# Convolution instructions moved from before a softmax to behind it and between attention steps

## What was changed

Of VectorE's convolution steps 21 to 28 the first four stay ahead of the compressed softmax. Steps 25 to 27 go behind it, between the splits of units 14 and 15, where steps 29 and 30 stood. Step 28 and all later ones go between the attention steps: one step each in attention steps 0 to 3, two each in 4 to 6, and the last one in 7. TensorE's dummy products between the compressed scores and the transposes of their softmax (`keep_warm`) go from 24 to 14. The arithmetic is the same.

```diff
             split_lo(13)
-            conv_steps(21, 24)
-            conv_steps(24, 29)
+            conv_steps(21, 25)
             dve.wait_ge(kv_ps, 2)
...
             split_lo(14)
-            conv_steps(29, CONV_W)
+            conv_steps(25, 28)
             split_lo(15)
...
                 if m < 6:
                     att_scores(m + 2)
-                conv_steps(CONV_W + m, CONV_W + m + 1)
-                if m == LATE - 1:
+                conv_steps(28 + m + max(m - 4, 0), 29 + m + max(m - 3, 0))
+                if m == 7:
                     ch.wait()
                     v.tensor_copy(st[:, 61:62], yT[:, 2, 0:1]).then_inc(conv_vec, 1)
                 att_out(m)
...
             last.then_inc(sc_ps, 1)
-            keep_warm(24)
+            keep_warm(14)
             pe.wait_ge(pc_sb, 1)
```

## The computation

```python
def mixer_nsa_conv(u, ...):                 # 256 tokens, 1024 wide
    q, kv, g, glu = split(u @ w_in)
    kc, vc = compress_blocks(...)           # 15 compressed keys and values
    p_c = masked_softmax(q @ kc * scale)    # compressed attention, 8 heads
    o_c = p_c @ vc
    ...
    o_s = selected-block attention          # with 4 blocks and top-16 all are selected
    o_w = window attention                  # window 512 covers all 256 tokens
    o = g0 * o_c + g1 * o_s + g2 * o_w
    a, b = split(glu)
    c = conv_depthwise(a * sigmoid(b), 31 taps, causal) + conv_b   # 512 channels
    c = silu(layer_norm(c))
    return concat(o, c) @ w_out
```

## Baseline

| | before |
|---|---|
| median of 3 runs | 1568.47 us (1567.37 to 1571.18) |
| profiled execution | 1570.18 us |
| its span in the profile | 1568.3 us |
| TensorE (PE) busy | 1378.4 us, 88% of the span |
| VectorE (DVE) busy | 1065.9 us, 68% |
| ScalarE (ACT) busy | 862.5 us, 55% |
| GpSimd (POOL) busy | 230.2 us, 15% |
| convolution instructions (L1075) in the chain that ended last | 2% of the span |

### Its profile

One profiled execution on the slowest core, in us unless ns is written; L12 is line 12 of the kernel. 1 busy time (PEld: TensorE's weight loads), 2 busy tenths in 40 slices (PEclk: granted clock), 3 DMA queues, 4 the chain that ended last, 5 costly groups with the idle time before them and its releaser, 6 DMA issues.

```text
span 1568.3 us, 21648 instructions
## 1 busy us (share of the span) xinstructions
PE 1378.4 (88%) x6749; PEld 974.6 (62%) x6750; DVE 1065.9 (68%) x1003; ACT 862.5 (55%) x885; POOL 230.2 (15%) x176
## 2 busy tenths in 40 slices
PE   5988899999898688679996889889999999888886
PEld 5976778888777544446564444445888788444442
DVE  4897654444574777267774776776888888876775
ACT  4334444434533565346663665665777677666663
POOL 0690000000000300020000500600600600500000
PEclk9995999999999799889998999999999999999999
DMA  9731045555407499737774899999999899899993
GB/s 321 240 108 54 28 147 188 187 187 188 135 25 297 137 389 396 264 136 260 259 251 161 309 393 395 393 397 392 394 376 336 319 372 366 319 392 395 393 394 126
DMA packets 200611, 424.26 MB, mean 271 GB/s; under 512 B 9886, under 2 KB 46962, under 8 KB 200562
## 3 DMA queue, kind: packets, MB, share of 16 engines
q1 hardware_dynamic: 195732, 419.57, 74.3%
q10 hardware_dynamic: 4830, 4.00, 0.8%
HBM read 422.49 MB, written 1.05 MB: 270 GB/s over the span
## 4 chain that ended last, share of the span: by engine, by line
PE 65%; DVE 16%; ACT 9%; issue 5%; DMA 3%; ACTq 1%; DVEq 1%; POOL 0%; SPq 0%; POOLq 0%
PE ps L1578 14%; PE ps L1580 14%; PE ps L1579 14%; DVE w_lo L1007 7%; PE ps L2021 5%; ACT w_hi L555 5%; PE ps L2022 4%; DMA raw<-in_moe_w_up 2%; DVE raw L1075 2%; PE ps L1979 2%; PE ps L2090 2%; PE ps L2127 2%; PE ps L2141 2%; DVE raw L1447 1%; ACT raw L853 1%
## 5 line engine op out<-in xcount | busy, mean ns | idle before, releaser
L1007 DVE TENSOR_TENSOR w_lo<-raw,w_hi 128x2048 fp32r<-128x2048 f32 x266 | 599.9, 2286 | 164.3 <-ACT w_hi L555 164.1
L555 ACT ACTIVATE w_hi<-raw 128x2048 fp32r x266 | 505.1, 1914 | 124.5 <-PE ps L2022 39.3
L1578 PE MATMUL ps<-w_hi,ra 128*128 128x512 f32 (+2 forms) x704 | 276.3, 393 | 20.3 <-issue 11.9
L2021 PE MATMUL ps<-w_hi,ra 128*128 128x512 f32 x490 | 208.8, 426 | 93.9 <-DVE w_lo L1007 79.8
L1579 PE MATMUL ps<-w_lo,ra 128*128 128x512 f32 (+2 forms) x704 | 268.7, 382 | 0.0
L1580 PE MATMUL ps<-w_hi,ra 128*128 128x512 f32 (+2 forms) x704 | 268.7, 382 | 0.0
L2021 PEld LDWEIGHTS ps<-w_hi,ra 128*128 128x128 f32 x490 | 93.8, 191 | 189.3 <-DVE w_lo L1007 141.5
L1001 DVE TENSOR_TENSOR w_lo<-raw,w_hi 128x2048 fp32r<-128x2048 f32 x62 | 142.7, 2306 | 93.7 <-ACT w_hi L550 93.5
L2022 PE MATMUL ps<-w_lo,ra 128*64 128x512 f32 x490 | 195.2, 398 | 0.0
L1578 PEld LDWEIGHTS ps<-w_hi,ra 128*128 128x128 f32 (+1 forms) x704 | 130.8, 186 | 69.4 <-issue 31.9
L550 ACT ACTIVATE w_hi<-raw 128x2048 fp32r<-128x2048 f32 x62 | 118.6, 1918 | 73.6 <-PE ps L1580 68.4
(11 more groups left out here) (276 smaller groups left out, 1666.7 us busy)
## 6 DMA issues: line engine op xcount, KB each, us to landing
raw<-in_moe_w_up SPq DMA_DIRECT2D x112, 1024.0 KB, 8.7
raw<-in_moe_w_gate SPq DMA_DIRECT2D x112, 1024.0 KB, 8.8
raw<-in_moe_w_down SPq DMA_DIRECT2D x112, 1024.0 KB, 9.5
raw<-in_ffn_w_gate SPq DMA_DIRECT2D x22, 512.0 KB, 3.9
raw<-in_ffn_w_up SPq DMA_DIRECT2D x22, 512.0 KB, 4.9
raw<-in_ffn_w_down SPq DMA_DIRECT2D x11, 1024.0 KB, 4.8
raw<-in_nsa_conv_w_in SPq DMA_DIRECT2D x9, 1024.0 KB, 11.9
raw<-in_gmlp_w_in SPq DMA_DIRECT2D x8, 1024.0 KB, 5.1
```

What stands on the lines that cost most here:

```text
L555: a.activation(w_hi[:, p % PARTS, :], moe_raw(e, p, b), ACT.Copy).then_inc(hi_done, n)
L1007: v.tensor_tensor(w_lo[:, p % PARTS, :], moe_raw(e, p, b), w_hi[:, p % PARTS, :].bitcast(F32), ALU.subtract).then_inc(lo_done, n)
L1578: t_.matmul(dst, lh, rh, start=start, stop=False)
L2021: t_.matmul(dst, both, rh, start=start, stop=False)
```

## Expected

The prediction had VectorE set the pace, with TensorE waiting for its softmax: 5.1 us gained at the next split less 0.4 in the attention steps is 4.7 us, or 1563.8, leaned to 1563.3 us, range 1557 to 1568.

## Measured

Run time stayed within half a per cent, down by 0.39%.

| | before | after |
|---|---|---|
| median of 6 runs each | 1568.22 us (1567.37 to 1571.28) | 1563.03 us (1561.26 to 1564.08) |
| ratio after/before | | 0.9961, 95% interval 0.9949 to 0.9974 |
| span of the profiled execution | 1568.3 us | 1560.6 us |

A forecast was written before the change was run, and what follows sets the result against it.

The forecast's parts named there:

- The softmax comes 7.1 us earlier: Compressed softmax on VectorE: 12 of 24 convolution instructions stay ahead, 12 x 0.60 = 7.1 us earlier, near 111.4.
- The split of the weight unit behind the nine instructions gains 5.1 us: VectorE behind the softmax: nine convolution instructions instead of six end near 122.3; the next split, before at 127.43, gains about 5.1 us.
- Between the attention steps the moved instructions cost 0.4 us: Attention steps: the first three mostly fill waits for TensorE; from the fourth, one added instruction delays ScalarE's last exponentials about 0.4 us.
- A shorter idle stretch can only help the clock: TensorE ahead of its transposes: less than 7.21 us idling can only help a mostly lower-clock stage; leans slightly below the sum.
- The clock stays low through the last steps: Last attention steps: about 7 us of TensorE work on the chain would double, giving 1570.8 us; chance of slower 0.06.
- Later stages should keep the gain: Stages behind the attention: they wait on this one and should keep the 4.7 us.

## Looking back

### Why the time came out as forecast, and the reasons did not

The forecast was 1563.3 us and 1563.03 was measured, but the sum behind it does not hold: that the two agree is luck. The main cause of the 5.2 us is one instruction more in VectorE's program, not the earlier softmax. With one idle wait added to the kernel before, and nothing moved, it took 1563.68 us instead of 1568.14 (ratio 0.9967, 0.9953 to 0.998). With the change complete but for the wait of an empty convolution step, so that VectorE had as many instructions as before, it took 1567.16 (ratio 0.9989, 0.9979 to 1.0). The two effects make 5.5 us together; the change itself gained 5.2 us in one measurement and 7.8 in another (ratios 0.9961 and 0.9952, the latter 0.9936 to 0.9968).

- **"The softmax comes 7.1 us earlier": held.** The write that TensorE waits for came 7.4 us earlier (113.40 against 120.84).
- **"The split of the weight unit behind the nine instructions gains 5.1 us": held.** It began at 122.52 instead of 127.43, 4.9 us earlier, and so did the attention's first exponentials (127.56 against 132.58).
- **"Between the attention steps the moved instructions cost 0.4 us": failed.** The forecast took VectorE's waits for TensorE as room for them. Those waits were there because TensorE ran at half clock (0.50 in 142 to 152 us before). After the change it ran at the full clock from about 138 us (0.98 in 142 to 152), the waits were gone, and from 138.80 to 150.75 the chain that ended last went through VectorE alone, with two triples of convolution instructions on it, 1.18 us each. A second profile of the kernel before had a clock of 0.93 in 142 to 152 us, and there the chain also ran through VectorE alone (144.17 to 154.53), with single instructions of 0.39 us in the same two places. Against that one the move cost 2 x (1.18 - 0.39) = 1.6 us. In the first pair of profiles the half clock before hides it: the lead grew from 5.0 us at the first exponentials to 6.2 at the last score statistic, VectorE's last step on the attention scores. In the second pair it shrank from 5.2 to 3.2.
- **"A shorter idle stretch can only help the clock": failed.** It looked at the wait ahead of the softmax, which did shrink from 7.21 to 2.29 us. The change made another: TensorE now waited 2.70 us for exponentials that VectorE's queue had delayed, and its granted clock was 0.51 from 152 to 176 us. The kernel before showed 0.86 and 0.75 there in two profiles. The same 16 products then took 3.67 us instead of 2.00. That low stretch was in all four profiles with the change's order, and in each the clock fell during this wait (at 151.7 us in the first). It was in none of four with one convolution instruction in each attention step, so it goes with the order; that the 2.70 us set it off was not tested by itself.
- **"The clock stays low through the last steps", the way named to end slower: this is what happened,** and it took more of the lead than the moved instructions did. From the last score statistic to the last attention output the changed kernel took 11.3 us. The kernel before took 6.6 in one profile, at full clock, and 8.5 in the other, where the clock fell at 167.3 us. So the low clock cost 2.9 to 4.7 us and not the 7 of the forecast. Where ScalarE splits the first weight unit behind the attention (unit 16) the lead was 2.65 us in one pair of profiles (181.30 against 183.95) and 1.1 in the other (181.48 against 182.57). Nor did the kernel end at 1570.8 us, as forecast for this case: even with the instruction count held, it still gained 1.0 us by the medians.
- **"Later stages should keep the gain": they did more than that, for a reason that the forecast did not have.** Far behind the change, in a loop with 25 rounds over five experts with few tokens, VectorE's sequencer spent 0.16 us between a wait and the register instruction behind it. With one more instruction ahead of the loop it spent 0.04. A round took 14.44 us instead of 14.57. The first gap, 0.42 us, also became 0.04. Together they make 24 x 0.12 + 0.38 = 3.3 us of the 4.5 that the idle wait gave; the rest is within that measurement's interval.

All four profiles without the extra instruction show these gaps, the change's order among them, and all four with it show none, the old order among them. Neither the order nor the warm-up products make them; the count of VectorE's instructions ahead of the loop decides between the two counts that were run. What in the position matters, and what any third count would do, was not tried.

The 14 warm-up products did not gain anything either: with 24 put back the changed kernel took 1561.08 us, against 1562.68 for the change beside it.

The Trainium skill, page "Runtime: NRT & Kernel Launch", section "Instruction fetch mechanics", says that a sequencer fetches its code ahead in blocks, and that a taken branch to code outside what it holds stalls it. That would make a loop's cost depend on where its code lies, as the 0.16 and 0.04 us here do. But the gap in the trace is in the middle of the loop's body, between two instructions that follow each other. The profiles list the DMA packets that carry instructions, 49 in each execution, and from 558 to 618 us, where four of the rounds lie, none of the eight profiles has one. So as far as these lists go there is no fetch at these gaps, and what makes them stays open.

### What to carry to other kernels

A change that adds or drops an instruction also moves all code behind it on that engine. When the gain is below half a per cent, follow the lead along the timeline to the last instruction, and if it grows in code that was not touched, run the old kernel with an idle instruction added before crediting the reorder. Room that an engine has while it waits for a slower one is not room once that one runs faster: ask for each gap which state made it.

### What the runs showed of the hardware

- One idle wait on VectorE took 4.5 us off a kernel of 1568 us. Of these, 3.3 are seen in the trace as gaps of 0.16 us that became 0.04 in the body of a loop some 380 us behind it.
- TensorE's granted clock in a stage of small products did not follow the idle time ahead of the stage: ahead of the softmax 4.9 us of idling were removed, and the 24 us at the stage's end were still at the lower level where they had mostly been at the full one.
- Its edges move between executions of one kernel: in 142 to 152 us two profiles of the kernel before show 0.50 and 0.93. The Trainium skill, page "TensorE: Matmul & The Clock Gate", section "Part 1: The HAM clock gate (the "warmup" mystery)", says that the point of change varies from run to run. These two agree, and by more than the half microsecond of the page's example: the clock rose at 155.7 us in one and at 143.4 in the other. The changed kernel's two profiles did not show it, at 0.98 and 0.99 there.
